# Hymba layer on one core: the last norm's sums, scaled residuals and sample rows regrouped

### What is the reference?

```python
            h = rmsnorm(x, norm_ffn[l]) * (1.0 + sc2) + sh2
            x = x + gt2 * hier_moe(h, w_router_group[l], w_router_expert[l],
                                   w_exp_gate[l], w_exp_up[l], w_exp_down[l])
        sh_f, sc_f = adaln(c, w_ada_final, b_ada_final, 2)
        y = rmsnorm(x, norm_final) * (1.0 + sc_f) + sh_f
```

### What does the change do?

The last sums of squares: DVE adds the squares of tiles 0 to 3, 4 to 7 and 8 to 11 into three tiles `sq_quad`, and PE sums those three, and tiles 12 to 15 each by itself: 7 groups of two matmuls in place of 16. The scaled residuals: ACT makes all 16, POOL none. The samples: residuals, shift and output stand as one block of 128 partitions, a row for each sample and tile (b, k), by 128 columns. So one transpose takes the place of 16, twice; one output block the place of four; and the samples' sums come from a DVE reduction over k, a copy that repeats each sum 16 times, and one matmul with its own mean, root and reciprocal. PE does `last_turn(3)` and `last_turn(4)` ahead of that matmul.

```diff
-        END_DVE = (0, 2, 4, 6, 7, 9, 10, 11)
-        END_ACT = (1, 3, 5, 8)
+        END_DVE = (0, 2, 4, 6, 7, 8)
+        END_ACT = (1, 3, 5)
...
-            sp.dma_start(y_sample[:, 0, :], ys_tok).then_inc(S("y_out"), 16)
+            sp.dma_start(y_sample[:, 0, :].rearrange("b (k d) -> (b k) d", d=P), ys_all).then_inc(S("y_out"), 16)
...
-            for k in range(0, KD, 2):
-                pool.wait_ge(S("m_done"), k + 1)
-                pool.tensor_scalar(u_end[:, k, 0:NP_], xt[:, k, 0:NP_], gscale[:, k, 0:1], None, ALU.mult)\
-                    .then_inc(S("u_pool"), 1)
...
-                if k % 2:
-                    act.activation(u_end[:, k, 0:NP_], xt[:, k, 0:NP_], ACT.Identity, scale=gscale[:, k, 0:1])\
-                        .then_inc(S("u_act"), 1)
+                act.activation(u_end[:, k, 0:NP_], xt[:, k, 0:NP_], ACT.Identity, scale=gscale[:, k, 0:1])\
+                    .then_inc(S("u_act"), 1)
...
+                    dve.tensor_copy(shs_in.rearrange("p (b k) -> p k b", k=KD), mod[:, M_SHF, :, 1:COND])\
+                        .then_inc(once("shs_in_ready")[0], 1)
...
+                j, i = (k - 2) // 4, (k - 2) % 4
+                if k >= 3 and j < 3 and i > 0:
+
+                    dve.wait_ge(S("sq_end"), k - 1)
+                    if i > 1:
+                        dve.wait_ge(S("sq_quad"), 3 * j + i - 1)
+                    dve.tensor_tensor(sq_quad[:, j], sq_end[:, k - 3, 0:NP_] if i == 1 else sq_quad[:, j],
+                                      sq_end[:, k - 2, 0:NP_], ALU.add).then_inc(S("sq_quad"), 1)
...
+            dve.wait_ge(*once("sq_s"))
+            dve.tensor_reduce(sqs, sq_end[:, :, NP_:NT].rearrange("p k b -> p b k"), axis=AX.X, op=ALU.add)\
+                .then_inc(once("sqs_ready")[0], 1)
+            dve.wait_ge(*once("sqs_ready"))
+            dve.tensor_copy(sqs_all.rearrange("p (b k) -> p b k", k=KD), sqs.unsqueeze(2).to_broadcast([P, NS, KD]))\
+                .then_inc(once("sqs_wide")[0], 1)
             dve.wait_ge(*once("rs_ps_end"))
...
+            last.then_inc(once("rs_sum")[0], 1)
+            dve.wait_ge(*once("rss_ps"))
+            dve.tensor_scalar(ms_tok[:, TC:3], pb[7][:, TC:3], 1.0 / D, EPS, ALU.mult, ALU.add).then_inc(once("rss_sum")[0], 1)
             dve.wait_ge(*once("rs_root"))
-            dve.reciprocal(ms_tok, ms_tok).then_inc(once("rs_tok")[0], 1)
+            dve.reciprocal(ms_tok[:, 0:TC], ms_tok[:, 0:TC]).then_inc(once("rs_tok")[0], 1)
+            dve.wait_ge(*once("rss_root"))
+            dve.reciprocal(ms_tok[:, TC:3], ms_tok[:, TC:3]).then_inc(once("rss_tok")[0], 1)
...
-                    for b in range(4, 8):
-                        sh_turn(b)
+                    pe.wait_ge(*once("shs_in_ready"))
+                    sh_turn(4)
...
-            LAG = 3
-            for k in range(KD + LAG):
-                if k < KD:
-                    last_scatter(k)
-                if k >= LAG:
-                    last_squares(k - LAG)
+            for k in range(KD):
+                last_scatter(k)
...
+                if k in (7, 11):
+                    last_quad(k // 4 - 1)
+            last_quad(2)
+            for k in range(12, KD):
+                last = last_squares(k)
             last.then_inc(once("rs_ps_end")[0], 1)
             pe.wait_ge(S("m_done"), KD)
-            for b in range(3, 12):
+            last_turn(3)
+            last_turn(4)
+            pe.wait_ge(*once("sqs_wide"))
+            pe.wait_ge(*once("rs_sum"))
+            pe.matmul(pb[7][:, TC:3], sqs_all, ones[:, 0:1], start=True, stop=True).then_inc(once("rss_ps")[0], 1)
+            for b in range(5, 9):
                 last_turn(b)
```

More of the change, by code:

```diff
@@ L366, in y_end @@
                 return y_tok[:, b % 2, cols], sh_rows[:, cols], b % 2
-            cols = slice((b - 8) * BANK, (b - 7) * BANK)
-            return ys_tok[:, cols], shs_rows[:, cols], TC
+            return ys_all, shs_rows, TC
         def own(x):
@@ L1150, in sh_out @@
                 else:
[L1151 removed]
+                    act.copy(shs_rows, pb[3 + b % 4][:, 0:P]).then_inc(S("sh_evac"), 1)
             for b in range(4):
@@ L1892, in _ @@
             dve.wait_ge(*once("rs_tok"))
-            dve.wait_ge(S("sh_evac"), 8)
+            dve.wait_ge(S("sh_evac"), 5)
             for b in END_DVE:
+                if b == 8:
+                    dve.wait_ge(*once("rss_tok"))
                 dve.wait_ge(S("yo_ps"), b + 1)
                 dst, row, c = y_end(b)
-                rows = dst.shape[0]
-                dve.scalar_tensor_tensor(out=dst, in0=pb[END_BANKS[b % 6]][0:rows, :], scalar=ms_tok[0:rows, c:c + 1],
+                w = dst.shape[1]
+                dve.scalar_tensor_tensor(out=dst, in0=pb[END_BANKS[b % 6]][:, 0:w], scalar=ms_tok[:, c:c + 1],
@@ L2593, in sh_turn @@
                     pe.wait_ge(S("sh_evac"), b - 3)
[L2594 to L2600, removed]
+                    last = pe.transpose(pb[3 + b % 4][:, 0:P], shs_in, ident[:])
+                else:
+                    for j in range(4):
+                        last = pe.matmul(pb[3 + b % 4][:, j * P:(j + 1) * P],
+                                         mod[:, M_SHF, 4 * b + j, 0:1].to_broadcast([P, P]), ident[:], start=True, stop=True)
                 last.then_inc(S("sh_ps"), 1)
@@ L2734, in last_scatter, with last_sums, last_quad @@
                 pe.matmul(out, y_hi[:, k * P:(k + 1) * P], pwt, start=False, stop=True).then_inc(S("m_last"), 1)
+            def last_sums(x, start, stop):
+                for c in range(TC):
+                    last = pe.matmul(pb[SUM_BANKS[c]][:, c:c + 1], x[:, c * P:(c + 1) * P], ones[:, 0:1], start=start, stop=stop)
+                return last
+            def last_quad(j):
+                pe.wait_ge(S("sq_quad"), 3 * j + 3)
+                last_sums(sq_quad[:, j], j == 0, False)
             def last_squares(k):
                 pe.wait_ge(S("sq_end"), k + 1)
[L2739 to L2742, removed]
+                return last_sums(sq_end[:, k, 0:NP_], False, k == KD - 1)
             def last_turn(b):
@@ L2773, in _ @@
                     last_turn(2)
-            pe.wait_ge(*once("sq_s"))
-            for k in range(KD):
-                last = pe.matmul(pb[7][0:NS, TC:3], sq_end[:, k, NP_:NT], ones[:, 0:1], start=(k == 0), stop=(k == KD - 1))
+                if k in (7, 11):
[3 more added lines that the diff above has]
+                last = last_squares(k)
             last.then_inc(once("rs_ps_end")[0], 1)
             pe.wait_ge(S("m_done"), KD)
-            for b in range(3, 12):
+            last_turn(3)
[4 more added lines that the diff above has]
+            for b in range(5, 9):
                 last_turn(b)
```

40 lines of the change are left out of this document (23 added, 17 removed).

### Where does the old version spend its time?

How to read it: one execution, slowest core, us unless ns; L and a number is a source line. 1 busy time by engine, 2 the same in 40 slices (tenths; PEclk the granted TensorE clock), 3 DMA queues, 4 the chain that set the end, 5 groups by cost and what they waited for, 6 DMA issues and landing times.

```text
span 1881.0 us, 32932 instructions
## 1 busy us (share of the span) xinstructions
PE 1767.1 (94%) x14043; PEld 1122.0 (60%) x14043; DVE 666.9 (35%) x1434; ACT 470.0 (25%) x773; POOL 220.6 (12%) x304
## 2 busy tenths in 40 slices
PE   6689999999989999899999999999999999999998
PEld 2168879988856667898544444444444444444446
DVE  1145564455662554643322222122221122211223
ACT  3044333334621211344411111111111111111113
POOL 1000000011038870343000000000000000000002
PEclk8789999999999999899999999999999999999997
DMA  9989885675388879241899999999999999999991
GB/s 368 417 284 337 313 305 135 202 246 157 135 309 324 331 314 368 97 135 62 365 422 429 428 429 429 428 428 429 429 429 428 429 428 429 428 429 429 428 429 50
DMA packets 124814, 629.63 MB, mean 335 GB/s; under 512 B 10460, under 2 KB 78356, under 8 KB 83223
## 3 DMA queue, kind: packets, MB, share of 16 engines
q1 hardware_dynamic: 118846, 608.45, 80.4%
q0 software_dynamic: 5120, 17.44, 2.7%
q10 hardware_dynamic: 754, 2.33, 0.3%
HBM read 618.65 MB, written 9.56 MB: 334 GB/s over the span
## 4 chain that ended last, share of the span: by engine, by line
PE 41%; DMA 14%; DVE 1%; issue 1%; SPq 0%; ACT 0%; DVEq 0%; ACTq 0%
PE pb L2653 24%; DMA ring<-in_w_exp_gate 14%; PE pb L2627 4%; PE pb L2633 2%; PE pb L2010 2%; PE pb L2011 1%; PE pb L2012 1%; PE pb L2661 1%; PE pb L2634 1%; PE pb L2740 1%; PE pb L2540 0%; PE pb L2760 0%; SPq L497 0%; DVE xt L1830 0%; PE pb L2703 0%
## 5 line engine op out<-in xcount | busy, mean ns | idle before, releaser
L2653 PE MATMUL pb<-ring,pj 128*64 128x512 f32 x2048 | 458.6, 601 | 26.8 <-DMA ring<-in_w_exp_gate 26.8
L2653 PEld LDWEIGHTS pb<-ring,pj 128*64 128x64 f32 x2048 | 149.1, 138 | 300.5 <-issue 297.1
L2010 PE MATMUL pb<-ht_parts,ring_parts 128*128 128x264 f32 x1056 | 308.7, 292 | 7.2 <-DVE ring_parts L1303 6.2
L2011 PE MATMUL pb<-ring_parts 128*128 128x264 f32 x1056 | 301.5, 285 | 0.0
L2012 PE MATMUL pb<-ring_parts 128*128 128x264 f32 x1056 | 301.2, 285 | 0.0
L2661 PE MATMUL pb<-ring,pj 128*64 128x512 f32 x1024 | 223.3, 594 | 0.0
L2010 PEld LDWEIGHTS pb<-ht_parts,ring_parts 128*128 128x128 f32 x1056 | 201.4, 191 | 23.5 <-issue 15.3
L2011 PEld LDWEIGHTS pb<-ring_parts 128*128 128x128 f32 x1056 | 201.5, 191 | 0.0
L2012 PEld LDWEIGHTS pb<-ring_parts 128*128 128x128 f32 x1056 | 200.2, 190 | 0.0
L1303 DVE TENSOR_TENSOR ring_parts<-ring,ring_parts 128x2048 fp32r<-128x2048 f32 x50 | 114.6, 2292 | 172.6 <-ACT ring_parts L788 172.5
L2661 PEld LDWEIGHTS pb<-ring,pj 128*64 128x64 f32 x1024 | 72.2, 137 | 138.9 <-issue 136.9
(11 more groups left out here) (468 smaller groups left out, 2002.8 us busy)
## 6 DMA issues: line engine op xcount, KB each, us to landing
ring<-in_w_exp_gate SPq DMA_DIRECT2D x64, 2048.0 KB, 15.2
ring<-in_w_exp_up SPq DMA_DIRECT2D x64, 2048.0 KB, 17.2
ring<-in_w_exp_down SPq DMA_DIRECT2D x64, 2048.0 KB, 15.7
ring<-in_w_ada SPq DMA_DIRECT2D x32, 2048.0 KB, 15.0
ring<-in_w_in SPq DMA_DIRECT2D x24, 2048.0 KB, 8.9
pj<-in_w_ada SPq DMA_DIRECT2D x32, 1024.0 KB, 7.5
ring<-in_w_ada_final SPq DMA_DIRECT2D x16, 2048.0 KB, 12.8
ring<-in_w_out SPq DMA_DIRECT2D x8, 2048.0 KB, 9.1
```

Source lines behind the costliest of these rows:

```text
L2010: pe.matmul(out, hi[:, k, :], ht_lo[:, k, :], start=(k == 0), stop=False)
L2011: pe.matmul(out, lo[:, k, :], ht_hi[:, k, :], start=False, stop=False)
L2653: last = pe.matmul(pb[step // 2][SLOT * q:SLOT * q + SLOT, :], xg[:, k, SLOT * q:SLOT * q + SLOT], w[q][:, j, :], start=(k == 0), stop=(k ...
```

### How fast was the old version?

| | |
|---|---|
| median of 3 runs | 1889.29 us (1887.69 to 1890.84) |
| profiled execution, its own time | 1882.74 us |
| its span | 1881.0 us |
| the expert loop on PE | about 912 to 1846 us |
| the last stage, up to the last sum | 1846.3 to 1869.7 us |
| from the last sum to the end | 1869.7 to 1881.0 us |

### What was predicted before the run?

Weight DMAs were taken to bound the expert loop, PE its start and the last stage. Terms -1.0 (start), -5.6 (sums) and +1.9 (end) gave -4.7, a median of 1884.6 us; 8-in-10 range 1880.0 to 1887.5.

### Did it help?

The kernel needs nearly the same time, 0.45% less.

The changed kernel takes 1881.28 us (median of 15 runs, 1870.21 to 1887.35), the kernel before 1889.29 in 15 runs beside it: a ratio of 0.9955, 95% interval 0.9935 to 0.9975, or 8.5 us less (0.0045 x 1889.29). The forecast was 4.7 us less.

The account below looks back on a forecast made before the run.

Parts of the forecast that it names:

- the likeliest case: Whole kernel: 4.7 us saved, median 1884.6 us, chance 0.51, own range 1882.5 to 1886.5.
- the clock rival: Last stage: PE's clock comes back, ACT becomes the bound; 9.2 us saved in all, 1880.1 us, chance 0.18.
- the signs that I had named against it: PE idle between scatters waiting for DVE; clock 1.00 in the last stage; samples' matmul sooner than 2 us after last sum.
- the handshake rival: Last stage: waits between engines handing tiles round cost 2.3 us, leaving 2.4 saved, 1886.9 us; chance 0.25.
- Start of the loop: Ahead of the expert loop: one transpose for 16 lets PE start 1.0 us earlier, behind DVE's evacuation; bounds 0 and 1.6.
- Last stage: Sums of squares on PE: 7 groups for 16, samples' sums gone; 5.6 us saved, 8.1 kept for the range.
- if PE stays the bound at the low clock: Last stage: condition on the 5.6 us saving, with PE at 1.2 GHz and 0.80 us for a group.
- The saving of 4.8 us: Last stage: alternative estimate from the skill's 107 ns weight load; it would give a time of 1885.4 us.
- DVE and ACT hidden with some 4 us to spare: Last stage: DVE's additions done at 1858.3 and ACT's scalings at 1859.8, ahead of PE's last sum at 1864.0.
- After the last sum: Kernel's end: prompt's reciprocal waits behind the samples' mean, so the output starts later; 1.9 us lost, bounds 0.8 and 2.1.
- count on its draining: Kernel's end: the saturated output DMA queue, filled at the same cadence, sets the end, so the 1.9 us loss stands.
- the line that I had considered and dropped: Kernel's end: the samples' block comes early, giving 1.1 us back if the path ended with SP's issue.

Follow-up runs that it names:

- turns_back: The changed kernel with sixteen transposes of the samples' shift put back ahead of the expert loop; 1882.34 us in one execution.
- sums16: The changed kernel with all 16 groups of sums back on PE and no additions on DVE; 1889.16 us, ratio 0.9991 to the kernel before.
- quads_timed: The kernel before with the grouped sums alone (DVE's nine additions, 7 groups on PE), timed in rounds; 1883.09 us, ratio 0.9959 to the kernel before.
- best: The changed kernel with prompt's statistics first, all nine output blocks on DVE, tile 12's sum ahead of the third group; 1880.68 us, ratio 0.9945 to the kernel before.
- act_scales: The kernel before with all 16 scalings on ACT and none on POOL; 1891.8 us in one execution.
- prompt_first: The changed kernel with the prompt's mean, root and reciprocal ahead of the samples'; 1881.54 us in one execution.
- pool_adds: The changed kernel with the nine additions of squares on POOL instead of DVE; 1878.99 us in one execution.
- pool_late: The changed kernel with two more additions on POOL behind its last one, on data nobody uses; 1890.7 us in one execution.
- dve_out: The changed kernel with the prompt's statistics first and all nine output blocks made by DVE, none by ACT and POOL; 1884.88 us in one execution.

### Why was the forecast right in direction and short in size?

The time fell in the range, but not by the likeliest case: its saving was half of what happened, and 1881.28 lies below its own range (1882.5 to 1886.5) and 1.2 us from the clock rival's 1880.1. Two of the signs that I had named against it showed up plainly: PE waits for DVE's additions (0.8 us, and 0.3 more for an evacuation between two scatters, where the handshake rival had 2.3), and the granted clock shows 1.00 inside the last stage. The third, the samples' matmul sooner than 2 us behind the last sum, hangs on how it is read: the matmul starts 1.60 behind it (1872.38 - 1870.78) and ends 2.02 behind it (1872.80), and the forecast's 2.3 was its end.

**Start of the loop: -1.0 forecast, -0.7 measured.** The wait was named rightly, for DVE's evacuation. DVE keeps its time (it starts 0.04 behind the gather, as in the earlier trace rows, and takes 0.62). The term was too large by the 0.36 us at which PE follows the end of DVE's evacuation, where I had allowed a few hundredths. turns_back gives 0.77 with one transpose more, which agrees.

**Last stage: -5.6 forecast, -7.05 measured.** The main mechanism holds: sums16 and quads_timed show that PE's nine groups are nearly all of the gain. The size was off because of the condition put on it, "if PE stays the bound at the low clock", and neither half of it held. The seven groups left took 4.9 us of the chain and not 5.6; the last 20 passes took 3.22, where 20 x 0.20 is 4.0, since the clock came back to 1.00 about 11 us into the stage and fell again behind it. And DVE took 5.7 us of the chain. The two work against each other, and these runs do not give a price to each. Granted clock of each us from the first of the last scatters on, from windows of 1 us:

| kernel | us 1 to 17 of the stage | stage, us |
|---|---|---|
| before | 1.00 x4, .62, then .50 to the end | 23.36 |
| sums16 | 1.00 x4, .76, then .50 to the end | 22.28 |
| after | 1.00 x4, .59, .50 x6, .99, 1.00, 1.00, .72, .50 x2 | 16.31 |
| turns_back | 1.00 x3, .91, .50 x6, .67, 1.00 x6 | 15.30 |
| quads_timed | 1.00 x6, .75, .50, .50, .54, 1.00 x6, .87 | 15.50 |
| best | 1.00 x4, .55, .50 x5, .54, 1.00 x6 | 15.3 |

It returned within the stage in all nine traces with grouped sums and in none of the three with sixteen groups (before, sums16, act_scales). So the clock rival, to which I gave 0.18, was partly true: the stage takes 16.2 to 16.3 where the clock falls again before the last sum, and 15.3 to 15.5 where it stays. Even then it saves 8.1 us and not the rival's 9.1. The rival had ACT as the next bound at 0.71 for a tile; the traces show ACT at that pace by itself, but held to 0.80 by DVE's evacuation and addition (best).

The prediction's price of a pass, 0.20 us, is confirmed at the 1.2 GHz level (sums16: 3.20 for 16 passes) and is 0.12 at 2.4 GHz (turns_back: 2.39 for 20). By the Trainium skill (TensorE: Matmul & The Clock Gate, LDWEIGHTS) a weight load takes its columns / 1.2 ns, by estimate 107 ns for 128; the trace comes near it at the upper level alone. The saving of 4.8 us estimated from it was further off than the 5.6 from the rows.

**DVE and ACT hidden with some 4 us to spare: this did not hold; POOL's part did.** DVE and ACT were to be done 5.7 and 4.2 us ahead of the last sum (1858.3 and 1859.8 against 1864.0); they were done 2.3 and 1.3 us ahead of it, and DVE stands in the chain. The price of a tile was right, 0.46 and 0.80 with an addition. What the forecast left out is that PE and DVE wait for each other by turns: PE for DVE's additions, DVE for PE's scatters (three times 0.40 to 0.49 us between 1861 and 1864.2). That POOL's scalings gave nothing by themselves, act_scales bears out. (A reading of the earlier trace rows was off too, though nothing rests on it: the DMA share stands at 9 from half of the span on, not from two fifths.)

**After the last sum: +1.9 forecast, 0.0 measured. This is the step that failed outright.** Its first half was sound in kind: the first output came 1.56 us later (forecast 1.95) for the order of the two reciprocals, and prompt_first takes 1.6 out by turning it. The queue of output DMAs moved too: its last bytes came 8.9 us after the last sum before and 10.5 after. The failure is the sentence that I "count on its draining", that is, that the queue sets the end. The end of before was POOL's: SP was ready 1.0 us before the span ended, and POOL's drain, 3.9 us behind POOL's last addition, ended 0.3 before it. The change took the samples' shift off POOL, and with it this hold. The other half came by the line that I had considered and dropped: with its block single, the samples' DMA is only 0.68 later (8.36 against 7.68), and SP is ready 2.65 us behind its issue before and 2.8 after, thus 0.8 later. 0.8 on SP's side, less the 0.8 by which POOL had held the end, makes the 0.0.

That it is just 0.0 is this pair of traces. The four traces with the end of before have 10.7 to 11.6 us, the four with that of the changed kernel 11.3 (after, sums16) and 10.4 and 10.5 (turns_back, pool_adds, where the clock was at 1.00 at the last sum). None bears out a loss of 1.9, which was the largest error of the sum; that the total stayed within the range owes something to its bounds being wide, for this error and that of the last stage have the same sign.

**What stays open.** Why the clock fell a few tenths of an us sooner or later in kernels with the same code ahead of it, and when it comes back, is not settled by these runs; it is worth up to 1 us of the stage. Nor do they show what PE's clock alone and what DVE's additions alone are worth in the stage, or why the loop took 934.4 us in one trace and at most 932.1 in the others.

### What carries over to other kernels?

When a stage is bound by many tiny matmuls, adding their inputs first on an engine that is idle beside it is worth the passes removed, here about 0.66 us for each group of four passes, the clock's part included; see only that the adding engine and the one behind it keep under PE's pace per tile, and expect them to be near the bound afterwards. Cost the last microseconds by asking which engine finishes its program last, not which output lands last: a late start can be free if another engine held the end. Compare stretches between two events of one trace, when the span's scatter is as large as the effect.

### What did the runs show that was not expected?

- POOL's drain at the end of the program lasts until 3.9 to 4.0 us after POOL's last instruction, in all ten traces in which POOL works at the end, for example 1876.84 to 1880.7 before, 1877.67 to 1881.6 after, 1875.36 to 1879.3 in prompt_first, 1884.81 to 1888.7 in pool_late. Where POOL has no work at the end its drain lies far ahead (at 906.5 in dve_out) and holds nothing.
- PE's first matmul starts 0.36 us behind the end of the DVE instruction it waits for, at the loop's start (922.62 to 922.98).
- The same code of the last stage takes 15.3 or 16.3 us, and the granted clock differs with it. Two kernels that differ by an edit 930 us ahead of the stage fell on either side; whether through the edit or by chance is not shown.
- The same code of the end takes 10.4 or 11.3 us after the last sum (turns_back, after); at the two levels of the clock its first eight transposes take 0.93 and 1.81.
